# The last parts of the gate vector taken forward, one output block moved behind them, and the ending given to VectorE alone, in a hybrid attention and state-space layer on eight cores

### What does this kernel compute?

```python
mod = c @ w_ada + b_ada
shift, scale, gate = mod[:, :D_MODEL], mod[:, D_MODEL:2 * D_MODEL], mod[:, 2 * D_MODEL:]
...
mixed = jnp.concatenate([o_attn, o_ssm], axis=-1) @ w_out
return layer_norm(DEEPNORM_ALPHA * x + gate[:, None, :] * mixed, ln_g, ln_b)
```

### Which lines change?

What it does, by places:

- In `OUT_ORDER` the block (5, 1) goes behind (6, 0) and (7, 0). Half 0 is then complete three blocks before the end (as before), and the three last blocks are all of half 1.
- `OUT_LAST[0]` is 2 where it was 3: in pass 3 TensorE does one block less between the two `turn_probs`, so that all later blocks move up by one and six stand behind `turn_heads(3)` where five stood.
- `HIGHS` of pass 3 is (2, 4, 1, 1) where it was (3, 4, 1, 0).
- ScalarE issues the transfers of gate parts 6 and 7 in pass 2 right after its three high parts, ahead of `oc`; they stood around `mah` of pass 2.
- VectorE sums part 6 in pass 2 ahead of `og`, and part 7 in pass 3 ahead of `low(26)`; both stood in pass 3 behind `low(28)`.
- `gate_high` goes ahead of `oc` in pass 3. `gate_out(1)` goes ahead of `low(30)`.
- GpSimd's addition and ScalarE's scaling are gone. VectorE does multiply, add and statistics of half 0, then the same of half 1.
- The last pass and the store are in pieces of 512, 256 and 256 columns.

```diff
-OUT_ORDER = [(kt, n) for kt in tuple(range(8, 16)) + tuple(range(6)) for n in range(2)] + [(6, 0), (7, 0), (6, 1), (7, 1)]
+OUT_ORDER = [(kt, n) for kt in tuple(range(8, 16)) + tuple(range(6)) for n in range(2)][:-1] + [(6, 0), (7, 0), (5, 1), (6, 1), (7, 1)]
...
-OUT_LAST = (3, 3, 2)
+OUT_LAST = (2, 3, 2)
...
-HIGHS = ((0, 0, 2, 2), (2, 0, 2, 2), (2, 3, 2, 2), (3, 4, 1, 0))
+HIGHS = ((0, 0, 2, 2), (2, 0, 2, 2), (2, 3, 2, 2), (2, 4, 1, 1))
...
-            for n in range(2):
-                c = slice(n * HB, (n + 1) * HB)
+            for n, c in enumerate((slice(0, HB), slice(HB, HB + HB // 2), slice(HB + HB // 2, D))):
                 sp.wait_ge(y_final, n + 1)
                 sp.dma_start(out[:, c], yn[:, c]).then_inc(out_stored, 16)
...
-            c = slice(0, HB)
-            pool.wait_ge(xo_scaled, 1)
-            pool.wait_ge(res_gated, 1)
-            pool.tensor_tensor(res[:, c], res[:, c], xo[:, c], ALU.add).then_inc(res_added, 1)
...
                 highs(HIGHS[p][1])
+                if p == 2:
+                    gate_weights(6)
+                    gate_weights(7)
+                if p == 3:
+                    gate_high()
                 for ct in range(2):
                     act.wait_ge(pv_ready, 2 * p + ct + 1)
...
-                if p == 3:
-                    gate_high()
                 highs(HIGHS[p][2])
-                if p < 3:
+                if p < 2:
                     gate_weights(2 * p + 2)
...
             act.preload_act_table_set("sqrt_and_others")
-            act.wait_ge(xo_in_s, 16)
-            act.activation(xo[:, 0:HB], xo[:, 0:HB], ACT.Copy, scale=ALPHA).then_inc(xo_scaled, 1)
...
                 else:
+                    gate_part(7)
                     low(26)
                     low(28)
...
-                gate_part(2 * p)
-                gate_part(2 * p + 1)
-                if p == 3:
+                if p < 3:
+                    gate_part(2 * p)
+                    gate_part(2 * p + 1)
+                else:
                     gate_low()
                 dve.wait_ge(exp_done, 2 * p + 2)
                 ch.link(dve.reciprocal(rinv[:, 2 * p:2 * p + 2], sm[:, 2 * p:2 * p + 2]))
+                if p == 2:
+                    gate_part(6)
                 dve.wait_ge(oh_ready, p + 1)
...
-            low(30)
             gate_out(1)
+            low(30)
...
-            dve.wait_ge(w_used, used(NBLK - 3))
-            dve.tensor_tensor(res[:, c0], bk(6), gacc[:, c0], ALU.mult).then_inc(res_gated, 1)
-            dve.wait_ge(w_used, used(NBLK - 1))
-            ch.link(dve.tensor_tensor(res[:, c1], bk(7), gacc[:, c1], ALU.mult))
-            m = ch.mark(dve.scalar_tensor_tensor(res[:, c1], xo[:, c1], ALPHA, res[:, c1], ALU.mult, ALU.add))
-
-            dve.wait_ge(res_added, 1)
-            dve.bn_stats(bns[:, 0:6], res[:, c0])
+            dve.wait_ge(w_used, used(NBLK - 4))
+            for i, c in enumerate((c0, c1)):
+                if i == 1:
+                    dve.wait_ge(w_used, used(NBLK - 1))
+                ch.link(dve.tensor_tensor(res[:, c], bk(6 + i), gacc[:, c], ALU.mult))
+                ch.link(dve.scalar_tensor_tensor(res[:, c], xo[:, c], ALPHA, res[:, c], ALU.mult, ALU.add))
+                m = ch.mark(dve.bn_stats(bns[:, 6 * i:6 * i + 6], res[:, c]))
```

More of the change, by code:

```diff
@@ L276, in build_program @@
         gate_hi, gate_split = sem("gate_hi"), sem("gate_split")
-        xo_scaled, res_gated, res_added = (sem(n) for n in ("xo_scaled", "res_gated", "res_added"))
         stat_ready, root_ready, y_final = (sem(n) for n in ("stat_ready", "root_ready", "y_final"))
@@ L444, in _ @@
                 weights(WO0 + i)
-            for n in range(2):
-                c = slice(n * HB, (n + 1) * HB)
+            for n, c in enumerate((slice(0, HB), slice(HB, HB + HB // 2), slice(HB + HB // 2, D))):
                 sp.wait_ge(y_final, n + 1)
                 sp.dma_start(out[:, c], yn[:, c]).then_inc(out_stored, 16)
-            sp.wait_ge(out_stored, 2 * 16)
+            sp.wait_ge(out_stored, 3 * 16)
         @block.gpsimd
@@ L1718, in _ @@
                                   mah[:, 2 * p:2 * p + 2, :].bitcast(F32), ALU.subtract).then_inc(ma_split, 1)
+            gate_out(1)
             low(30)
-            gate_out(1)
             dve.wait_ge(xo_in_s, 16)
@@ L1724, in _ @@
             c0, c1 = slice(0, HB), slice(HB, D)
-            dve.wait_ge(w_used, used(NBLK - 3))
-            dve.tensor_tensor(res[:, c0], bk(6), gacc[:, c0], ALU.mult).then_inc(res_gated, 1)
-            dve.wait_ge(w_used, used(NBLK - 1))
-            ch.link(dve.tensor_tensor(res[:, c1], bk(7), gacc[:, c1], ALU.mult))
-            m = ch.mark(dve.scalar_tensor_tensor(res[:, c1], xo[:, c1], ALPHA, res[:, c1], ALU.mult, ALU.add))
-            dve.wait_ge(res_added, 1)
-            dve.bn_stats(bns[:, 0:6], res[:, c0])
+            dve.wait_ge(w_used, used(NBLK - 4))
[5 more added lines that the diff above has]
+                m = ch.mark(dve.bn_stats(bns[:, 6 * i:6 * i + 6], res[:, c]))
             ch.need(m)
-            ch.link(dve.bn_stats(bns[:, 6:12], res[:, c1]))
             dve.bn_aggr(bns[:, 12:14], bns[:, 0:12]).then_inc(stat_ready, 1)
@@ L1741, in _ @@
             ch.link(dve.reciprocal(bns[:, 17:18], bns[:, 16:17]))
-            for n in range(2):
-                c = slice(n * HB, (n + 1) * HB)
+            for c in (slice(0, HB), slice(HB, HB + HB // 2), slice(HB + HB // 2, D)):
                 dve.scalar_tensor_tensor(yn[:, c], yn[:, c], bns[:, 17:18], lnb[:, c], ALU.mult, ALU.add).then_inc(y_final, 1)
```

### What does the profiler show before the change?

The page is one execution under the profiler, slowest core; times in us unless marked ns, Lnnn a source line. Parts: engine busy times, 40 slices in busy tenths (PEclk is TensorE's granted clock), DMA queues, the critical chain, the costliest instruction groups (busy, mean ns, idle before and its releaser), DMA issues.

```text
span 330.8 us, 4723 instructions; the slowest of 8 cores (328.5 to 330.8 us)
## 1 busy us (share of the span) xinstructions
PE 317.9 (96%) x1766; PEld 275.0 (83%) x1766; DVE 221.4 (67%) x351; ACT 159.6 (48%) x276; POOL 129.6 (39%) x108
## 2 busy tenths in 40 slices
PE   8999999999999999999999999999999999999980
PEld 5977778989998888888888888889788989898960
DVE  0788897999786999672526532697795453463866
ACT  2233333953345474433496445464555363656550
POOL 1000000332055785666677565811500360836420
PEclk9999999999999999999999999999999999999997
DMA  7999998042043552354524344348299280637501
GB/s 145 322 316 314 332 317 301 9 129 55 0 105 119 155 132 74 99 158 128 150 81 143 106 127 127 99 157 285 38 299 293 61 264 3 222 97 185 197 0 63
DMA packets 21800, 51.32 MB, mean 155 GB/s; under 512 B 2449, under 2 KB 3601, under 8 KB 21522
## 3 DMA queue, kind: packets, MB, share of 16 engines
q1 hardware_dynamic: 20050, 44.91, 45.4%
q10 hardware_dynamic: 1728, 6.12, 6.0%
HBM read 50.50 MB, written 0.52 MB: 154 GB/s over the span
## 4 chain that ended last, share of the span: by engine, by line
PE 73%; DMA 14%; DVE 8%; SPq 2%; ACT 2%; issue 1%; DVEq 0%; ACTq 0%
PE banks L494 19%; PE banks L496 19%; PE banks L495 19%; DMA xin<-xt 8%; DMA kv_raw<-w_kv 5%; DVE cx L1382 4%; PE banks L663 3%; PE banks L648 2%; PE banks L828 2%; PE banks L769 1%; PE banks L747 1%; PE banks L805 1%; PE banks L804 1%; PE banks L850 1%; ACT cx L984 1%
## 5 line engine op out<-in xcount | busy, mean ns | idle before, releaser
L471 POOL TENSOR_TENSOR wl<-raw,wh 128x512 fp32r<-128x512 f32 (+1 forms) x53 | 71.6, 1371 | 154.4 <-ACT wh L930 154.4
L930 ACT ACTIVATE wh<-raw 128x512 fp32r<-128x512 f32 (+1 forms) x63 | 36.8, 616 | 54.8 <-PE banks L496 29.1
L471 POOL TENSOR_TENSOR wl<-spare,wh 128x512 fp32r<-128x512 f32 (+1 forms) x26 | 34.0, 1323 | 29.3 <-ACT wh L930 29.3
L494 PE MATMUL banks<-uh,wh 128*128 128x512 f32 (+1 forms) x112 | 42.6, 380 | 0.0
L496 PE MATMUL banks<-uh,wl 128*128 128x512 f32 (+1 forms) x112 | 41.9, 374 | 0.0
L495 PE MATMUL banks<-ul,wh 128*128 128x512 f32 (+1 forms) x112 | 41.8, 374 | 0.0
L1382 DVE SCALAR_TENSOR_TENSOR cx<-banks,colv_sb,cx 128x1023 f32<-128x1023 f32 (+2 forms) x21 | 26.9, 1282 | 0.7
L1291 DVE CUSTOM_DVE_ANT_0 wada<-wada,crow,colv_sb 128x1024 f32<-128x1024 f32 x16 | 19.9, 1283 | 8.3 <-DMA wada<-w_ada_rows 8.3
L930 ACT ACTIVATE wh<-spare 128x512 fp32r<-128x512 f32 (+1 forms) x26 | 15.7, 620 | 19.8 <-PE banks L496 19.7
L535 PE MATMUL banks<-ul,wh 128*128 128x512 f32 x64 | 24.9, 389 | 0.0
L536 PE MATMUL banks<-uh,wl 128*128 128x512 f32 x64 | 24.9, 389 | 0.0
(11 more groups left out here) (263 smaller groups left out, 780.2 us busy)
## 6 DMA issues: line engine op xcount, KB each, us to landing
wada<-w_ada_rows SPq DMA_DIRECT2D x7, 1024.0 KB, 15.1
raw<-w_z SPq DMA_DIRECT2D x18, 256.0 KB, 3.0
raw<-w_out SPq DMA_DIRECT2D x16, 256.0 KB, 4.4
more<-w_out SPq DMA_DIRECT2D x16, 256.0 KB, 5.3
wgate<-w_gate ACTq DMA_DIRECT2D x8, 512.0 KB, 5.7
xin<-xt SPq DMA_DIRECT2D x7, 512.0 KB, 15.8
spare<-w_z SPq DMA_DIRECT2D x14, 256.0 KB, 2.7
raw<-w_xbc SPq DMA_DIRECT2D x9, 256.0 KB, 3.1
```

Source lines behind the costliest of these rows:

```text
L471: pool.tensor_tensor(lo, raw_of(b), hi.bitcast(F32), ALU.subtract).then_inc(w_split, 1)
L494: pe.matmul(dst, ah, bh, start=start, stop=False)
L930: act.activation(split_to(b)[0], raw_of(b), ACT.Copy).then_inc(w_hi, 1)
```

### What were the times without the change?

| | |
|---|---|
| time of the kernel before, three runs | 332.96 us median, 332.67 to 333.13 |
| the profiled execution's own time | 332.49 us |
| its span, slowest core (2) and fastest (3) | 330.8 us, 328.5 us |
| busy share of the span: PE, DVE, ACT, POOL | 96%, 67%, 48%, 39% |
| mean granted TensorE clock, core 2 | 0.995 |
| chain that ended last, by engine | PE 73%, DMA 14%, DVE 8% |

### Did it help?

The edit hardly moved the run time (-0.45%).

331.34 us median of 7 runs (330.86 to 332.14) against 332.93 of before (332.19 to 333.54) on the same chip: ratio 0.9955, 95% interval 0.994 to 0.997, that is 1.0 to 2.0 us. Run twice more beside other kernels, on one other chip on which before took 331.21 and 331.12, the changed kernel had 0.9968 (0.9957 to 0.9979) and 0.9971 (0.9960 to 0.9982): 1.06 and 0.96 us. Executions in which the cores of one die ran at a lower granted clock (four on this second chip, 334.96 to 372.45) are left out everywhere.

What follows compares the result with a forecast made beforehand. TensorE is busy 96% of the span, so only its waits and what follows its last matmul could give anything. 0.75 + 0.50 + 0.15 = 1.40 off 332.96 gave 331.6 us, range 331.1 to 332.7.

Steps and rivals of the forecast that it cites:

- The gate, 0.85: Pass 3: with the gate's low part off VectorE's way, `og` starts 1.15 behind `head_outputs`; 0.85 us gained on TensorE.
- VectorE free at 315.56: Pass 3: VectorE finishes the gate work by 314.85 even if it waits for two GpSimd operations, 0.7 ahead of `og`.
- Part 6 in pass 2, at nothing: Ahead of `og` in pass 2: the transfer lands at 299.1 to 299.4, its sum ends at 300.77; slack 0.4, cost nothing.
- The price of a later landing: Rival, pass 2: part 6 lands 4.2 to 5.5 behind its issue, TensorE waits 1.05 at `turn_heads(2)`; 332.65 us, chance 0.09.
- The moved block, "in itself worth nothing": Block moved from ahead of `values(3)` to behind `turn_heads(3)`: no gain in TensorE's work, but cover for the ending.
- The ending, 0.75 and 0.50: After `turn_heads(3)`: 0.75 of the gate's 0.85 reaches half 1's start; from there to the first full pass 0.50 gained.
- The last pass in three, 0.15 gained: Last pass and store in three pieces: 0.15 lost on VectorE, 0.3 saved by the store, net 0.15 us gained.
- The term for the store: Last store, 128 KB instead of 256 KB: up to 0.5 us less, at least nothing, taken as 0.3.
- The sum: Whole kernel: the terms 0.75, 0.50 and 0.15 make it 1.40 us faster.

Runs made afterwards that it cites:

- experiment 4: The kernel before with only the gate's steps moved (transfers, sums, high part, `gate_out(1)`): 330.29 us against 331.12 of before, ratio 0.9977.
- experiment 5: The changed kernel with the gate's steps put back as before, all else kept: 332.66 us against 332.55 of before, ratio 1.0010.
- experiment 7: The changed kernel with the transfers of parts 6 and 7 issued between the two `oc` of pass 2: 331.04 us against 331.21 of before, ratio 1.0003.
- experiment 6: The changed kernel with `OUT_LAST` and `HIGHS` of before, new block order kept: 332.11 us against 332.55 of before, ratio 0.9986.
- experiment 3: The kernel before with VectorE's new ending alone, in two halves, block order as before: 331.43 us against 331.12 of before, ratio 1.0009.
- experiment 1: The changed kernel with last pass and store in two halves, run twice: 331.27 us (0.9960 of before) and 330.26 (0.9967), the changed kernel beside the second 330.23.

### Why was the prediction right, and where it wasn't?

- **The gate, 0.85.** Right in mechanism and size: `og(3)` starts 1.16 behind `head_outputs(3)`, forecast 1.15; alone it is worth 0.83 (experiment 4). Without it nothing is left of the gain (experiment 5).
- **VectorE free at 315.56.** Right, with both low parts of VectorE behind a GpSimd operation. The margin was larger than counted: `gate_l` ended 1.5 ahead of `og`, not 0.7. One gap of 0.32 is left on TensorE there (forecast 0.4), where two of 0.28 and 0.59 stood.
- **Part 6 in pass 2, at nothing.** The result was right, and by luck: the way there was not. I had ScalarE issue the transfer with the last high part, 3.91 ahead of `head_outputs(2)`, and let it land in 3.4 to 3.7. It was asked for 4.95 ahead, since the issue did not wait for the high parts, and landed in 3.2 to 3.8. On core 3 VectorE was through at 299.3, ahead of `og`. On cores 0, 4 and 7 the sum met GpSimd's third low part (2.21 to 2.41 long), as forecast, and ended 1.14 to 1.16 behind the start of `head_outputs(2)` (forecast 1.20): `og` came no later, and the 0.4 of slack behind it stayed whole. The price of a later landing was right: 1.0 (experiment 7). But the chance of it, 0.09, was far too low for the issue that I counted on: experiment 7 issues the transfer 0.15 earlier than that, and there three of eight cores pay the price and the time is not told from before's. What saved the forecast is the 1 us by which the issue came earlier: it leaves 5.2 for the landing instead of 4.2.
- **The moved block, "in itself worth nothing".** Right only as TensorE's work. In this block order its place is fixed from two sides: put back, it leaves TensorE waiting 0.56 for `mal` (experiment 6), and with two blocks behind half 0 the new ending is slower than the old (experiment 3). The forecast named the second, at 0.7, and missed the first.
- **The ending, 0.75 and 0.50.** Right: half 1 starts 2.06 behind half 0 (2.04), 0.16 behind TensorE's end; the first full pass 2.41 behind it (2.39).
- **The last pass in three, 0.15 gained.** Wrong in sign: about 0.3 lost from the last pass's start to the span's end against before, about 0.2 between the runs with three pieces and those with two (experiment 1). The term for the store (0.3, scaled from the loads of 256 and 512 KB) is what failed: stores of 128 KB landed no sooner. VectorE's 0.15 was right (0.13), and so was the third store's issue, 0.21 later (forecast 0.1 to 0.2). The Trainium skill ("SBUF — State Buffer", section "The DMA setup-cost knee") gives about 2 us plus the bytes at 436 GB/s, by which the estimate for 128 KB less is 0.3 saved; the measured stores do not agree. Its rule against cutting transfers up pointed the right way.
- **The sum.** By the stretches the change brings 0.90, by the times 1.5, 1.06 and 0.96, by the forecast 1.40. The terms are 0.83 for the gate (0.85), 0.36 for block and ending (0.40) and 0.2 to 0.3 lost on the last pass (0.15 gained). The first measurement hides the missing 0.3 to 0.5 in its interval of 1 us, and that it came out so near 1.40 is luck; the stretches, which repeat to 0.05 up to the last pass, show what is missing.

What stays open is the landing of the last store: cores differ in the last stretch by 0.6 in one execution (4.07 to 4.67 in the changed kernel), more than what the third piece costs, and no run here shows why.

### What carries over to other kernels?

Measure a handoff once where it is free (here `head_outputs` to `og` in pass 2, 1.15) and compare it with the same handoff where other work stands ahead; the difference is what moving that work away is worth (here 0.85 forecast, 0.83 measured). An instruction that waits for a transfer, placed ahead of one on the path, is safe only if transfer and shared ports both have margin: here 0.9 us between two places of the issue decided whether three of eight cores lost 1 us, so find out what releases the issue, and don't read it from its place in the program. And a small piece at the end pays only if the transfer gets shorter for it, which a store of this size did not.

### What did the runs show of the hardware that wasn't expected?

- ScalarE issued a DMA at 294.49 that stands in its program behind three operations, of which the third ended at 296.1. What its start does agree with is the end of VectorE's sum that it waits for (294.50); so an issue whose wait is fulfilled does not wait for the engine to finish what stands ahead. In experiment 7, too, the transfers were issued ahead of the `oc` before them (293.92, `oc` from 294.53 on).
- When VectorE and GpSimd both had work for the shared ports, they took turns. On core 3 VectorE's operations ended at 309.33, 311.03 and 312.72, and GpSimd's two at 310.47 and 312.17 (2.06 and 1.74 long in the record, 1.29 alone): each end lies 1.1 (GpSimd) or 0.6 (VectorE) behind the other engine's last. So each low part of VectorE lost about one operation of GpSimd.

```profile
308.41 3.76 POOL L469 TENSOR_TENSOR wl<-more,wh 128x512 fp32r<-128x512 f32 x2 [0.78 <-ACT wh L923]
```

- Issuing a store of 256 columns took SyncE 0.43 and 0.45 us, one of 512 columns 0.35.
